# Merging and output projection of the first mixer as one stage with one ring of weight panels

**Trace summary.** How to read it: one execution, slowest core, us unless ns; L and a number is a source line. 1 busy time by engine, 2 the same in 40 slices (tenths; PEclk the granted TensorE clock), 3 DMA queues, 4 the chain that set the end, 5 groups by cost and what they waited for, 6 DMA issues and landing times. The chain is left out here.

```text
span 3016.8 us, 40640 instructions
## 1 busy us (share of the span) xinstructions
PE 2931.4 (97%) x14435; PEld 2498.1 (83%) x14435; DVE 1776.2 (59%) x3705; ACT 1056.3 (35%) x1501; POOL 795.7 (26%) x498
## 2 busy tenths in 40 slices
PE   8998999999999999999999999999989999999998
PEld 6766778888788888899999997888877877788887
DVE  6585565677687772068888885444264555454422
ACT  4333332333344543233333334322133235333322
POOL 0221202444433333467666630000010320000000
PEclk9999999999999999999999999999999899999999
DMA  4221332444345554489999982333251100233332
GB/s 154 79 93 54 137 105 99 139 136 149 130 159 182 197 184 172 151 331 359 355 359 358 363 318 84 95 95 103 92 142 43 36 29 1 77 105 98 95 95 69
DMA packets 178106, 454.12 MB, mean 151 GB/s; under 512 B 21425, under 2 KB 75313, under 8 KB 176818
## 3 DMA queue, kind: packets, MB, share of 16 engines
q1 hardware_dynamic: 154146, 359.78, 35.8%
q0 software_dynamic: 22528, 67.19, 5.7%
q10 hardware_dynamic: 1296, 25.36, 2.0%
HBM read 387.06 MB, written 65.01 MB: 150 GB/s over the span
## 5 line engine op out<-in xcount | busy, mean ns | idle before, releaser
L58 PE MATMUL cb_y<-cb_g_hi,s_hi 128*128 128x384 f32 x1024 | 343.3, 335 | 4.9 <-DVE cb_g_lo L2188 4.9
L60 PE MATMUL cb_y<-cb_g_hi,s_lo 128*128 128x384 f32 x1024 | 343.0, 335 | 0.0
L59 PE MATMUL cb_y<-cb_g_lo,s_hi 128*128 128x384 f32 x1024 | 343.0, 335 | 0.0
L559 POOL TENSOR_TENSOR s_lo<-ex_raw,s_hi 128x1024 fp32r<-128x1024 f32 x96 | 242.3, 2525 | 345.6 <-ACT s_hi L545 345.6
L58 PE MATMUL bs_ps<-x_hi,s_hi 128*128 128x512 f32 x576 | 229.1, 398 | 3.0 <-PEq L44 3.0
L60 PE MATMUL bs_ps<-x_hi,s_lo 128*128 128x512 f32 x576 | 224.5, 390 | 0.0
L59 PE MATMUL bs_ps<-x_lo,s_hi 128*128 128x512 f32 x576 | 224.3, 389 | 0.0
L2230 POOL DMA_INDIRECT cb_rows<-in_peer_v,ex_chosen x128 | 187.5, 1465 | 68.8 <-issue 37.0
L58 PEld LDWEIGHTS cb_y<-cb_g_hi,s_hi 128*128 128x128 f32 x1024 | 193.0, 189 | 5.3 <-DVE s_lo L2185 5.3
L59 PEld LDWEIGHTS cb_y<-cb_g_lo,s_hi 128*128 128x128 f32 x1024 | 193.1, 189 | 0.0
L60 PEld LDWEIGHTS cb_y<-cb_g_hi,s_lo 128*128 128x128 f32 x1024 | 192.9, 188 | 0.0
(11 more groups left out here) (549 smaller groups left out, 7050.4 us busy)
## 6 DMA issues: line engine op xcount, KB each, us to landing
ex_raw<-in_peer_u SPq DMA_DIRECT2D x96, 512.0 KB, 3.5
ex_raw<-in_peer_v SPq DMA_DIRECT2D x96, 512.0 KB, 7.1
ffn_raw<-in_gu SPq DMA_DIRECT2D x86, 512.0 KB, 3.5
hidden<-up_out SPq DMA_DIRECT2D x128, 256.0 KB, 2.1
routing<-br_out ACTq DMA_DIRECT2D x8, 3072.0 KB, 9.1
cb_route<-routing SPq DMA_DIRECT2D x32, 768.0 KB, 8.4
cb_unit<-hidden SPq DMA_DIRECT2D x128, 192.0 KB, 5.9
ffn_raw<-in_down SPq DMA_DIRECT2D x44, 512.0 KB, 3.5
```

Of the source, the lines that this page charges most:

```text
L58: pe.matmul(out, w_high, x_high, start=first, stop=False, skip_group_check=skip)
L59: pe.matmul(out, w_high, x_low, start=False, stop=False, skip_group_check=skip)
L60: return pe.matmul(out, w_low, x_high, start=False, stop=last, skip_group_check=skip)
L559: eng.tensor_tensor(self.lo[:, s, :], self.raw[s], self.hi[:, s, :].bitcast(F32), ALU.subtract).then_inc(self.split, 1)
```

**Timings so far.**

| what | value |
|---|---|
| median of 3 runs | 3019.96 us |
| the runs | 3020.53, 3011.91, 3019.96 us |
| profiled execution, its own time | 3018.49 us |
| its span | 3016.8 us |
| granted TensorE clock, mean over the span | 0.985 |
| PE busy | 2931.4 us, 97% of the span |
| DVE, ACT, POOL busy | 59%, 35%, 26% |
| bytes moved by DMA | 454.12 MB, 151 GB/s |

**Computes.**

```python
g = jax.nn.sigmoid(gates.reshape(bsz, s, N_BRANCHES, d))
merged = g[:, :, 0, :] * (y_a @ w_a_out[l]) + g[:, :, 1, :] * (y_b @ w_b_out[l])
h = h + merged @ w_o[l]

hn = rms_norm(h, norm2_g[l])
h = h + peer(hn, peer_wq[l], peer_subkeys[l], peer_u[l], peer_v[l])
```

**Patch.** Both stages become one, `merge_and_project`. One ring of 4 panels holds the 8 panels of `w_merge` and then the 8 of `w_o`; before, merging had a ring of 3 and the projection one of 4. POOL makes the low parts of panels 1 to 9, DVE those of 10 to 15. PE begins the projection's first panel directly behind the last merging product, and there waits for merged tile kc ahead of the matmuls that read it. Four banks for the projection stand beside the four of merging. `project_onto` stays for the second block.

```diff
-def merge_branches(nc, first, w, gates, then_load, ya_hi, ya_lo, yb_hi, yb_lo, m_hi, m_lo):
+def merge_and_project(nc, first, w_merge, gates, w_o, hT, then_load, ya_hi, ya_lo, yb_hi, yb_lo, m_hi, m_lo, plain):
+    n_all, R, G, BANKS = 2 * KC, RING, 3, 4
+    POOL_LOWS = KC + 2
...
+        ps = [c.ps(f"wo_ps{i}", [P, SEQ]) for i in range(BANKS)]
...
+        def wait_low(eng, k):
+            if k < POOL_LOWS:
+                eng.wait_ge(S["pool_split"], k)
+            else:
+                eng.wait_ge(S["late_split"], k - POOL_LOWS + 1)
+
+        def low_part(eng, k, done):
+            eng.wait_ge(S["high"], k + 1)
+            eng.tensor_tensor(lo[:, k % R, :], raw_of(k), hi[:, k % R, :].bitcast(F32), ALU.subtract).then_inc(done, 1)
...
+                for k in range(n_all):
+                    if k > R:
+                        wait_low(sp, k - R)
+                    if k:
+                        sp.dma_start(raw[:, k % R, :], w_merge[k] if k < KC else w_o[k - KC]).then_inc(landed[k % R], 16)
...
                 for n in range(KC):
-                    if n + 2 < KC:
-                        high(n + 2)
+                    high(n + 2)
...
                     act.copy(m_hi[:, n, :], m[:, n % 2, :]).then_inc(S["m_high"], 1)
+                plain.wait_gain(act)
+                for f in range(KC):
+                    if KC + f + 2 < n_all:
+                        high(KC + f + 2)
+                    if 1 <= f <= plain.ahead:
+                        act.wait_ge(S["taken"], f)
+                        plain.high_part(act, f - 1)
...
+                for k in range(1, POOL_LOWS):
+                    low_part(pool, k, S["pool_split"])
...
+                plain.wait_gain(dve)
+                for f in range(KC):
+                    if POOL_LOWS <= KC + f + 2 < n_all:
+                        low_part(dve, KC + f + 2, S["late_split"])
+                    if f:
+                        plain.low_part(dve, f - 1)
+                    dve.wait_ge(S["product"], KC + f + 1)
+                    dve.tensor_tensor(hT[:, f, :], hT[:, f, :], ps[f % BANKS][:], ALU.add).then_inc(S["taken"], 1)
...
+                for f in range(KC):
+                    k = KC + f
+                    wait_low(pe, k)
+                    if f >= BANKS:
+                        pe.wait_ge(S["taken"], f - BANKS + 1)
+                    for kc in range(KC):
+                        if f == 0:
+                            pe.wait_ge(S["m_split"], kc + 1)
+                        cols = slice(kc * P, (kc + 1) * P)
+                        last = three_products(pe, ps[f % BANKS][:], hi[:, k % R, cols], lo[:, k % R, cols],
+                                              m_hi[:, kc, :], m_lo[:, kc, :], kc == 0, kc == KC - 1)
+                    last.then_inc(S["product"], 1)
...
-        merge_branches(nc, first, d["w_merge"], d["gates"], lambda sp: first.load(sp, d["w_o"][0]), ya_hi, ya_lo,
-                       yb_hi, yb_lo, m_hi, m_lo)
-        project_onto(nc, first, "wo", m_hi, m_lo, d["w_o"], hT, lambda sp: first.load(sp, d["peer_wq"][0]),
-                     then_plain)
+        merge_and_project(nc, first, d["w_merge"], d["gates"], d["w_o"], hT,
+                          lambda sp: first.load(sp, d["peer_wq"][0]), ya_hi, ya_lo, yb_hi, yb_lo, m_hi, m_lo, then_plain)
```

More of the change, by code:

```diff
@@ L1596, in attend_selected @@
         turn_to_features(nc, "yb_turn", yb, N_HEADS, yb_hi, yb_lo, ident)
-def merge_branches(nc, first, w, gates, then_load, ya_hi, ya_lo, yb_hi, yb_lo, m_hi, m_lo):
+def merge_and_project(nc, first, w_merge, gates, w_o, hT, then_load, ya_hi, ya_lo, yb_hi, yb_lo, m_hi, m_lo, plain):
+    n_all, R, G, BANKS = 2 * KC, RING, 3, 4
+    POOL_LOWS = KC + 2
     with ExitStack() as ctx:
         c = Chip(nc, ctx)
-        R = 3
         raw = c.sb("mg_raw", [P, R, PANEL])
@@ L1607, in merge_branches, with raw_of @@
         lo = c.sb("mg_lo", [P, R, PANEL], F32R)
-        gate = c.sb("mg_gate", [P, R, 2, SEQ])
+        gate = c.sb("mg_gate", [P, G, 2, SEQ])
         m = c.sb("mg_m", [P, 2, SEQ])
         pa, pb = ([c.ps(f"mg_{x}{i}", [P, SEQ]) for i in range(2)] for x in ("pa", "pb"))
+        ps = [c.ps(f"wo_ps{i}", [P, SEQ]) for i in range(BANKS)]
         landed = [c.sem(f"mg_landed{i}") for i in range(R)]
-        gate_landed = [c.sem(f"mg_gate_landed{i}") for i in range(R)]
-        S = {x: c.sem(f"mg_{x}") for x in ("high", "split0", "split", "product", "gated", "a", "b", "merged", "m_high", "m_split")}
+        gate_landed = [c.sem(f"mg_gate_landed{i}") for i in range(G)]
+        S = {x: c.sem(f"mg_{x}") for x in ("high", "split0", "pool_split", "late_split", "product", "gated", "a", "b",
+                                           "merged", "m_high", "m_split", "taken")}
         panel0 = FirstPanel(c, "mg", first, hi[:, 0, :], lo[:, 0, :], S["high"], S["split0"])
-        def raw_of(n):
-            return raw[:, n % R, :] if n else first.raw[:]
+        def raw_of(k):
+            return raw[:, k % R, :] if k else first.raw[:]
+        def wait_low(eng, k):
[6 more added lines that the diff above has]
+            eng.tensor_tensor(lo[:, k % R, :], raw_of(k), hi[:, k % R, :].bitcast(F32), ALU.subtract).then_inc(done, 1)
         with nc.Block() as block:
@@ L1622, in _ @@
             def _(sp):
[L1623 to L1631, removed]
+                for k in range(n_all):
[3 more added lines that the diff above has]
+                        sp.dma_start(raw[:, k % R, :], w_merge[k] if k < KC else w_o[k - KC]).then_inc(landed[k % R], 16)
+                    if k < KC:
+                        if k >= G:
+                            sp.wait_ge(S["merged"], k - G + 1)
+                        sp.dma_start(gate[:, k % G], gates[2 * k:2 * k + 2].rearrange("n p s -> p n s")
+                                     ).then_inc(gate_landed[k % G], 16)
                 then_load(sp)
@@ L1635, in _, with high @@
             def _(act):
[L1636 to L1641, removed]
+                def high(k):
+                    act.wait_ge(landed[k % R], 16 * (k // R + min(k % R, 1)))
+                    if k >= R:
+                        act.wait_ge(S["product"], k - R + 1)
+                    act.copy(hi[:, k % R, :], raw_of(k)).then_inc(S["high"], 1)
                 def gated(n):
-                    act.wait_ge(gate_landed[n % R], 16 * (n // R + 1))
-                    act.activation(gate[:, n % R], gate[:, n % R], ACT.Sigmoid).then_inc(S["gated"], 1)
+                    act.wait_ge(gate_landed[n % G], 16 * (n // G + 1))
+                    act.activation(gate[:, n % G], gate[:, n % G], ACT.Sigmoid).then_inc(S["gated"], 1)
                 panel0.high_part(act)
@@ L1668, in _ @@
                 for n in range(KC):
-                    now = gate[:, n % R]
+                    now = gate[:, n % G]
                     dve.wait_ge(S["product"], n + 1)
@@ L1689, in _ @@
                     if n:
-                        pe.wait_ge(S["split"], n)
+                        wait_low(pe, n)
                     for out, y_hi, y_lo, at in ((pa[n % 2], ya_hi, ya_lo, 0), (pb[n % 2], yb_hi, yb_lo, 4)):
```

**Predicted.** The prediction took TensorE, busy 97% of the span, to bound the kernel. Removing 5.0 us of seam idle and 1.9 us of lower clock gives 6.9 us, about 0.23%; with a like draw, 3012 us, range 3005 to 3019.

**Outcome.** The kernel needs nearly the same time, 0.30% less.

| what | before | after |
|---|---|---|
| median | 3013.28 us (13 runs) | 3006.30 us (13 runs) |
| lowest and highest | 3008.66, 3020.90 us | 3002.12, 3013.68 us |
| profiled execution, its own time | 3018.49 us | 3013.68 us |
| its span | 3016.8 us | 3011.9 us |
| granted clock, mean | 0.985 | 0.986 |

The median falls by 6.98 us, 0.23%. The ratio estimated from all the runs, which is not the quotient of the medians, is 0.9970, with a 95% interval of 0.9960 to 0.9979 (6.3 to 12 us). The median of before is now that of 13 runs. The three shown ahead of the prediction, with a median of 3019.96 us, are among them: nine of the 13 lie between 3008.66 and 3014.44 us and four between 3017.50 and 3020.90 us, and two of the three are of those four. The profiled execution of after is the slowest of its 13, and its own time is 4.81 us under that of the profiled one of before.

The account below looks back on a forecast made before the run.

Parts of the forecast that it names:

- What bounds the kernel: Whole kernel: TensorE bounds it, busy for 97% of the span, with one matmul every 0.222 us in both joined stages.
- The pause of 5.0 us goes: Merging-projection seam: 21 matmuls (4.7 us) cover the last merged tile's 3.4 us, so 5.02 us of TensorE idle time vanishes.
- The pause also costs clock, 1.9 us: First 5 us behind the seam: clock 0.61, 14 matmuls instead of some 22.5; the missing 8.5, worth 1.9 us, return.
- Nothing else is added, and all that follows moves forward alike: After the seam: TensorE gets no added work, the next stage's seam stays, and everything later moves forward by the gain.
- a like draw after would lie near 3012 us: Whole kernel: three runs of before spread over 8.6 us, lowest alone; a like draw after lies near 3012 us.
- The sum of 6.9 us: Merging-projection seam and the stretch behind it: 5.0 us idle plus 1.9 us clock, about 0.23% gained.
- The odds: Whole kernel's time: faster by over 0.3% 0.31, within 0.3% 0.64, slower by over 0.3% 0.05.
- The way to a slower kernel: Elsewhere: unbroken TensorE gets the lower clock longer, or the later expert stage falls less well; 12 us lost, about 3025 us.

**Why the prediction was right in its mechanism and wrong in its time and odds.**

The main cause of the outcome: TensorE no longer pauses between merging and projection. The seam shrank from 5.41 to 0.23 us between matmul starts, and the projection from 45.27 to 43.29 us because the clock stayed at full speed. Together that is 7.16 us in the trace, and the medians moved by 6.98 us; the ratio estimated from all the runs is 0.9970, interval 0.9960 to 0.9979. Most of it is the overlap of the last merged tile with matmuls that do not need it: with TensorE made to wait for all merged tiles, 5.3 of the 7.2 us came back in the trace. The rest, 1.8 us, comes with the single stage, whose first projection panel is split ahead of the seam. That part is read from the trace alone.

- **What bounds the kernel: TensorE, so that a pause taken from it is gained at the end.** Right. TensorE is busy for 97% of the span before and after, and the medians moved by about what the seam gave.
- **The pause of 5.0 us goes, since 21 matmuls of the first panel need only tiles that are ready.** Right. The tile was ready 1.1 us ahead of the matmul that reads it, where 1.3 us were forecast. With TensorE made to wait for all merged tiles, and all else as in the changed kernel, the time was 3012.59 us, against 3012.61 us of the kernel before beside it (interval of the ratio 0.9983 to 1.0002): by the medians all of the gain was gone. The forecast took 5.0 us, the idle time alone; from start to start the seam shrank by 5.18 us.
- **The pause also costs clock, 1.9 us.** Right, 1.98 us. The forecast had not shown that the pause was the cause, since the burst of panel loads fell into the same 5 us. In one execution with 18 matmuls whose result nobody reads put into the seam of the kernel before, and the burst kept at 374 GB/s, the granted clock stayed at 1.00 and the projection took 43.46 us. The forecast's 0.222 us per matmul came from 81 matmuls counted in 18 us; the starts are 0.227 us apart, which changes no term by more than 0.1 us.
- **Nothing else is added, and all that follows moves forward alike.** Right within what can be seen. From the last projection matmul to the first of the next stage it is 2.79 us before and after, as forecast. The first profile of the changed kernel seemed to deny it, with 3.3 us lost in merging, but a second execution of the same kernel took 46.00 us there in place of 49.72 us.
- **From the sum to the predicted time: "a like draw after would lie near 3012 us".** This step failed. It took the median of three runs, 3019.96 us, as the level of the kernel before and allowed 1 us for its chance. That median was 6.7 us too high: 13 runs gave 3013.28 us, and two of the three had been among the four longest of the 13. The forecast called the lowest of the three, 3011.91 us, alone; it was the one near the level. The error of the time, 3012.0 - 3006.3 = 5.7 us, is those 6.7 us less the 1.1 us allowed. The sum of 6.9 us lies within 0.1 us of what the medians moved by. That closeness is in part luck: in a second sample, of 6 runs against 19, they moved by 7.9 us, and the interval of the first reaches from 6.3 to 12 us.
- **The odds: within 0.3% 0.64, faster by more 0.31.** This step failed as an answer to whether the time changes. Its likeliest class holds both a gain of 0.23%, which is what the sum said, and no change at all. The 13 runs on each side set the interval of the ratio to 0.9960 to 0.9979, clear of 1, so the kernel did get faster. Against the bound of 0.3% itself the outcome is open: the medians moved by 0.23% and the estimate from all the runs is 0.30%.
- **The way to a slower kernel: TensorE, unbroken for 97 us, is held at the lower clock elsewhere.** It did not happen. In the first profile of the changed kernel the clock was 1.00 in the windows from 310 us through 387 us.

The Trainium skill, page "TensorE: Matmul & The Clock Gate", section "What's actually happening", states 1.2 and 2.4 GHz as the clock's two levels, and says that "the default state is throttled, and activity releases the throttle". The trace agrees at this seam: in the kernel before, the starts are 0.42 to 0.43 us apart from the second to the tenth matmul behind the pause and about 0.23 us apart later, and with matmuls put into the seam the spacing was 0.23 us from the second on.

**What to carry to other kernels.**

A pause of the bounding matmul engine at a stage seam can be paid twice, once as idle time and once at the lower clock behind it: here 5.2 and 2.0 us. The pause can be closed without faster work on the other engines if the next stage's first matmuls are ordered so that the last tile is read last, and if the products ahead of it (4.8 us here) outlast its making (3.4 us). Size such a change from the seam in the trace and forecast the difference, not the level, since three runs can miss the level by as much as the change is worth.

**What the runs showed of the hardware.**

- The lower clock followed the pause with and without a burst of loads: in the 5 us behind the seam it was 0.61 behind a pause of 5.0 us at 360 GB/s, 0.69 behind one of 3.6 us at 115 GB/s, and 1.00 at 374 GB/s with no idle time over 0.74 us.
- A shorter pause cost clock in most executions and not in all: behind TensorE's wait of 2.40 us at the seam to the next stage, five profiles show six to eight intervals of 0.42 to 0.43 us between matmul starts, and the sixth, of the kernel that loads merging's second panel first, shows none over 0.35 us in the 11 us behind it.
- The same load of a weight panel, issued at the same place of the changed kernel, was used 4.95 us after the start of its issue in one execution and 7.09 us in another. In the latter TensorE waited 2.8 us for that panel in place of 0.7 us and its clock was 0.66 in the stretch from 305 to 310 us, so that 2.1 us in the arrival of the panel went with 3.7 us of merging (46.00 and 49.72 us). The longer issue by SyncE (1.65 us in place of 0.46 us) is seen beside it; that it is the cause was not shown.
- From the next stage's first matmul to the end of the span the six profiles took 2617.8 to 2622.3 us, and the two of the changed kernel 2618.2 and 2620.9 us. Part of the spread between executions is thus made there, behind the change.
